# Adding expert results to the output rows in DRAM by accumulating indirect transfers

## The diff under test

Each of the 16 row blocks of `xres` is stored to the output as soon as it is normed, and a spare block of 128 rows is added behind the output's 2048 rows. The gates go to a small DRAM array, and each tile gathers its 128 gates (4 bytes each) beside its token rows. The copies out of PSUM multiply by the gate. GpSimd then adds the tile to the output rows by an indirect transfer that accumulates; each waits until the one before it has landed. Rows without a token go to the spare block. The final gathers, adds and stores are gone.

```diff
+            e.dma_start(out=out_d[t * 128:(t + 1) * 128, :], in_=xres[:, t, :]).then_inc(out_stored.at(t, by=16), 16)
+        e.dma_start(out=out_d[S:S + 128, :], in_=xres[:, 0, :]).then_inc(out_stored.at("spare", by=16), 16)
+        sp.wait_ge(route_v, route_v.no("g2"))
+        e.dma_start(out=g_d.rearrange("(p j) o -> p (j o)", j=32), in_=gk[:]).then_inc(gates_stored.at(by=16), 16)
-        for i, (a, slot) in enumerate(tiles):
-            sp.wait_ge(y_lower, y_lower.no(i))
-            sp.wait_ge(y_upper, y_upper.no(i))
-            e.dma_start(out=y_d[a * 128:(a + 1) * 128, :], in_=yb[i % NY]).then_inc(sent[i % NY].at(i, by=16), 16)
...
             if i >= NH:
                 po.wait_ge(rows_turned, rows_turned.no(i - NH))
+            e.indirect_dma_start(out=gt[:, i:i + 1], out_offset=None, in_=g_d, in_offset=bass.IndirectOffsetOnAxis(ap=idxg[:, a:a + 1], axis=0),
+                                 bounds_check=last_gate, oob_is_err=False).then_inc(got_gate[i % NH].at(i, by=16), 16)
...
+        def scatter(i):
+            a, _ = tiles[i]
+            po.wait_ge(y_lower, y_lower.no(i))
+            po.wait_ge(y_upper, y_upper.no(i))
+            if i >= 1:
+                po.wait_ge(sent[(i - 1) % NY], sent[(i - 1) % NY].no(i - 1))
+            e.indirect_dma_start(out=out_d, out_offset=bass.IndirectOffsetOnAxis(ap=idxs[:, a:a + 1], axis=0), in_=yb[i % NY], in_offset=None,
+                                 bounds_check=last_out, oob_is_err=True, compute_op=ALU.add).then_inc(sent[i % NY].at(i, by=16), 16)
...
+        po.wait_ge(gates_stored, gates_stored.all())
         for i in range(4):
             gather(i)
...
             if i >= 1 and i - 1 + NSLOT < n_sent:
                 po.wait_ge(down_mm, down_mm.no(i - 1, 1))
                 load_dn(i - 1 + NSLOT)
+            if i == 1:
+                po.wait_ge(out_stored, out_stored.all())
+            if i >= 1:
+                scatter(i - 1)
+        scatter(n_sent - 1)
-        for t in range(NT):
-            if t >= 4:
-                po.wait_ge(tail_added, tail_added.no(t - 4, 1))
-            for k in range(2):
-                e.indirect_dma_start(out=tail[2 * (t % 4) + k], out_offset=None, in_=y_d,
...
-                e.activation(out=yb[(i - 1) % NY][:, 0:512], in_=ps[4][:], func=AF.Copy).then_inc(y_lower.at(i - 1), 1)
+                e.activation(out=yb[(i - 1) % NY][:, 0:512], in_=ps[4][:], func=AF.Copy, scale=gt[:, i - 1:i]).then_inc(y_lower.at(i - 1), 1)
...
-                e.tensor_copy(out=yb[(i - 1) % NY][:, 512:1024], in_=ps[5][:]).then_inc(y_upper.at(i - 1), 1)
-        for t in range(NT):
-            dv.wait_ge(got_tail[t % 4], got_tail[t % 4].no(t, 1))
...
-                e.scalar_tensor_tensor(out=xres[:, t, :], in0=tail[2 * (t % 4) + k], scalar=gk[:, 16 * k + t:16 * k + t + 1], in1=xres[:, t, :],
-                                       op0=ALU.mult, op1=ALU.add).then_inc(tail_added.at(t, k), 1)
+                e.tensor_scalar(out=yb[(i - 1) % NY][:, 512:1024], in0=ps[5][:], scalar1=gt[:, i - 1:i], scalar2=None, op0=ALU.mult).then_inc(y_upper.at(i - 1), 1)
```

More of the change, by code:

```diff
@@ L81 @@
 R_IOTA, R_STRI, R_TOK, R_PRI, R_THR, R_LT, R_P = 0, 128, 256, 288, 292, 308, 564
-R_W = 566
+R_W = 568
 def _make_consts():
@@ L101, in _make_route_consts @@
     c[:, R_STRI:R_STRI + 128] = p < np.arange(128)
-    c[:, R_TOK:R_TOK + 32] = np.arange(32) % 16
+    c[:, R_TOK:R_TOK + 32] = np.arange(32)
     c[:, R_PRI:R_PRI + 4] = 4 - np.arange(4)
@@ L107, in _make_route_consts @@
     c[:, R_P + 1:R_P + 2] = p + 1
+    c[:, R_P + 2:R_P + 3] = p + S + 1
     return c
@@ L264, in build_program @@
     rcst_d = din("rcst", [128, R_W])
-    out_d = nc.dram_tensor("out", [S, D], F32, kind="ExternalOutput").ap()
+    out_d = nc.dram_tensor("out", [S + 128, D], F32, kind="ExternalOutput").ap()
     wgu_d = nc.dram_tensor("wgu", [16 * 128, 8192], BF16, kind="Internal").ap()
     wdn_d = nc.dram_tensor("wdn", [16 * 128, 4096], BF16, kind="Internal").ap()
-    y_d = nc.dram_tensor("yrows", [(NTILE - 1) * 128, D], F32, kind="Internal").ap()
+    g_d = nc.dram_tensor("gates", [128 * 32, 1], F32, kind="Internal").ap()
     bt_d = nc.dram_tensor("btline", [128 * 1536], F32, kind="Internal").ap()
@@ L292, in build_program @@
     idxt = sb("idxt", [128, NTILE], mybir.dt.int32)
-    idxy = sb("idxy", [128, 32], mybir.dt.int32)
+    idxg = sb("idxg", [128, NTILE], mybir.dt.int32)
+    idxs = sb("idxs", [128, NTILE], mybir.dt.int32)
+    gt = sb("gt", [128, NTILE])
     gk = sb("gk", [128, 32])
@@ L369, in build_program @@
     xTb = [rsb[i].bitcast(BF16).rearrange("p (c n) -> p c n", n=128) for i in range(2)]
-    tail = [mflat[:, 2048 * i:2048 * (i + 1)].bitcast(F32) for i in range(8)]
     ab = [bta[:, 512 * i:512 * (i + 1)] for i in range(2)]
@@ L461, in build_program @@
     converted = signal("converted")
-    tail_added = signal("tail_added")
+    gates_stored = signal("gates_stored")
     out_stored = signal("out_stored")
@@ L476, in build_program @@
     sent = [signal(f"sent{i}") for i in range(3)]
-    got_tail = [signal(f"got_tail{i}") for i in range(4)]
+    got_gate = [signal(f"got_gate{i}") for i in range(6)]
     start = start_walk()
@@ L669, in pool_program @@
         last_token = e.to_reg(S - 1)
-        last_y = e.to_reg((NTILE - 1) * 128 - 1)
+        last_gate = e.to_reg(128 * 32 - 1)
+        last_out = e.to_reg(S + 127)
         def load_gu(i):
@@ L685, in gather @@
                 po.wait_ge(rows_turned, rows_turned.no(i - NH))
+            e.indirect_dma_start(out=gt[:, i:i + 1], out_offset=None, in_=g_d, in_offset=bass.IndirectOffsetOnAxis(ap=idxg[:, a:a + 1], axis=0),
+                                 bounds_check=last_gate, oob_is_err=False).then_inc(got_gate[i % NH].at(i, by=16), 16)
             e.indirect_dma_start(out=hrow[i % NH], out_offset=None, in_=h_d, in_offset=bass.IndirectOffsetOnAxis(ap=idxt[:, a:a + 1], axis=0),
                                  bounds_check=last_token, oob_is_err=False).then_inc(got_rows[i % NH].at(i, by=16), 16)
+        def scatter(i):
[6 more added lines that the diff above has]
+                                 bounds_check=last_out, oob_is_err=True, compute_op=ALU.add).then_inc(sent[i % NY].at(i, by=16), 16)
+        e.memset(gt[:], 0.0).then_inc(rows_zeroed.at("gates"), 1)
         po.wait_ge(row_turned, row_turned.all())
@@ L724, in pool_program @@
                 load_dn(i - 1 + NSLOT)
-        po.wait_ge(down_mm, down_mm.all())
-        for k in range(NY):
-            po.wait_ge(sent[k], sent[k].all())
-        for t in range(NT):
-            if t >= 4:
-                po.wait_ge(tail_added, tail_added.no(t - 4, 1))
-            for k in range(2):
-                e.indirect_dma_start(out=tail[2 * (t % 4) + k], out_offset=None, in_=y_d,
-                                     in_offset=bass.IndirectOffsetOnAxis(ap=idxy[:, 16 * k + t:16 * k + t + 1], axis=0),
-                                     bounds_check=last_y, oob_is_err=False).then_inc(got_tail[t % 4].at(t, k, by=16), 16)
+            if i == 1:
[3 more added lines that the diff above has]
+        scatter(n_sent - 1)
+        po.wait_ge(sent[(n_sent - 1) % NY], sent[(n_sent - 1) % NY].no(n_sent - 1))
     def pe_program(pe):
@@ L1031, in turn_rows @@
             pe.wait_ge(got_rows[i % NH], got_rows[i % NH].no(i))
+            pe.wait_ge(got_gate[i % NH], got_gate[i % NH].no(i))
             if i >= 1:
@@ L1232, in act_program @@
                     ac.wait_ge(sent[(i - 1) % NY], sent[(i - 1) % NY].no(i - 1 - NY))
-                e.activation(out=yb[(i - 1) % NY][:, 0:512], in_=ps[4][:], func=AF.Copy).then_inc(y_lower.at(i - 1), 1)
-        for t in range(NT):
-            ac.wait_ge(tail_added, tail_added.no(t, 1))
-            e.dma_start(out=out_d[t * 128:(t + 1) * 128, :], in_=xres[:, t, :]).then_inc(out_stored.at(t, by=16), 16)
+                e.activation(out=yb[(i - 1) % NY][:, 0:512], in_=ps[4][:], func=AF.Copy, scale=gt[:, i - 1:i]).then_inc(y_lower.at(i - 1), 1)
     def dve_program(dv):
@@ L1543, in dve_program @@
                         in1=iotab.unsqueeze(1).broadcast_to([128, 16, 128]), op=ALU.is_equal).then_inc(route_v.at("B", 1), 1)
-        e.tensor_scalar(out=tilef, in0=tileb, scalar1=128.0, scalar2=None, op0=ALU.mult).then_inc(route_v.at("start"), 1)
-        after("start")
-        e.tensor_tensor(out=idxy[:], in0=tilef, in1=rowb, op=ALU.add).then_inc(route_v.at("idxy"), 1)
         dv.wait_ge(table_mm, table_mm.all())
         tp, tk = ps[2][:, 0:NTILE], ps[2][:, NTILE:2 * NTILE]
+        second, spare, gidx = RU[:, 368:368 + NTILE], RU[:, 448:448 + NTILE], RT[:, 448:448 + NTILE]
         e.tensor_scalar(out=where, in0=tk, scalar1=128.0, scalar2=-1.0, op0=ALU.mult, op1=ALU.add).then_inc(route_v.at("where0"), 1)
@@ L1552, in dve_program @@
         after("where0")
-        e.tensor_tensor(out=where, in0=where, in1=tp, op=ALU.add).then_inc(route_v.at("where"), 1)
```

(22 more changed lines are left out.)

## What the kernel has to compute

```python
def hierarchical_moe(h, w_gr, b_gr, w_er, b_er, w_gate, w_up, w_down):
    t = h.reshape(-1, d)                       # 2048 tokens of 1024 on each core
    ...                                        # top-1 of 4 groups, then top-2 of its 4 experts
    gates = jnp.sum(jax.nn.one_hot(eid, N_EXPERTS, dtype=jnp.float32) * w[..., None], axis=1)
    y = jnp.zeros_like(t)
    for e in range(N_EXPERTS):                 # 16 experts, inner width 512
        a = jax.nn.silu(t @ w_gate[e]) * (t @ w_up[e])
        y = y + gates[:, e:e + 1] * (a @ w_down[e])
    return y.reshape(b, s_len, d)

x = x + hierarchical_moe(rms_norm(x, norm_ffn_g[l]), ...)
```

## Where the time went without the edit

| | |
|---|---|
| median of 3 runs | 1275.28 us (1271.86 to 1283.59) |
| span of the profiled execution, slowest of 8 cores | 1270.9 us |
| spans of the 8 cores | 1253.8 to 1270.9 us |
| PE, DVE, ACT, POOL busy over the span | 81%, 41%, 48%, 18% |
| 1050 to 1100 us: PE busy, DMA share, GB/s | 47.31 us, 0.72, 243 |
| 1100 to 1150 us: PE busy, DMA share, GB/s | 47.15 us, 0.82, 276 |
| 1190 to 1230 us: PE busy, DMA share, GB/s | 0.00 us, 0.99, 310 |
| 1230 to 1271 us: PE busy, DMA share, GB/s | 0.00 us, 0.86, 294 |

### Its profile

One profiled execution on the slowest core, in us unless ns is written; L12 is line 12 of the kernel. 1 busy time (PEld: TensorE's weight loads), 2 busy tenths in 40 slices (PEclk: granted clock), 3 DMA queues, 4 the chain that ended last, 5 costly groups with the idle time before them and its releaser, 6 DMA issues.

```text
span 1270.9 us, 20426 instructions; the slowest of 8 cores (1253.8 to 1270.9 us)
## 1 busy us (share of the span) xinstructions
PE 1024.6 (81%) x7133; PEld 540.1 (42%) x7133; DVE 526.3 (41%) x872; ACT 605.3 (48%) x969; POOL 228.9 (18%) x269
## 2 busy tenths in 40 slices
PE   2999999998989889877999789815898999999100
PEld 1455445454556556543444235412344444444000
DVE  1444434345533533535554347771222222222345
ACT  2456888676758768642444653302233333333000
POOL 1011000000000000000000000016344444441442
PEclk9899999999989999988999889957999999999655
DMA  9594996567789999999967501139978796886798
GB/s 216 120 201 80 120 125 110 101 120 156 107 154 122 131 123 121 132 110 132 110 83 89 77 1 67 68 107 315 326 246 278 241 315 198 274 297 205 222 314 289
DMA packets 51714, 209.74 MB, mean 165 GB/s; under 512 B 14717, under 2 KB 15517, under 8 KB 39584
## 3 DMA queue, kind: packets, MB, share of 16 engines
q0 software_dynamic: 33568, 149.23, 61.6%
q1 hardware_dynamic: 15408, 50.37, 12.1%
q10 hardware_dynamic: 2640, 8.85, 1.7%
HBM read 332.92 MB, written 88.34 MB: 331 GB/s over the span
## 4 chain that ended last, share of the span: by engine, by line
PE 66%; DMA 16%; DVE 8%; issue 5%; ACT 3%; POOL 2%; DVEq 0%; ACTq 0%; SPq 0%; POOLq 0%
PE ps L1050 10%; PE ps L819 9%; PE ps L910 8%; PE ps L933 8%; PE ps L1074 5%; DMA mixT<-yrows,idxy 4%; PE ps L958 4%; DMA aux<-wgu,idxw 4%; PE ps L881 3%; PE ps L792 3%; PE ps L886 3%; DMA big<-x 3%; PE ps L889 2%; DMA big<-wvp 2%; DMA big<-wgu,idxw 2%
## 5 line engine op out<-in xcount | busy, mean ns | idle before, releaser
L1153 ACT ACTIVATE et<-ps 128x1024 bf16<-128x1024 f32 x240 | 209.3, 898 | 86.6 <-PE ps L886 40.8
L910 PE MATMUL ps<-big,et 128*128 128x129 bf16 x1632 | 137.1, 225 | 19.9 <-DVE aux L1361 19.4
L933 PE MATMUL ps<-wrall,mixT 128*128 128x512 bf16 x512 | 123.1, 394 | 12.4 <-DVE big L1395 8.5
L910 PEld LDWEIGHTS ps<-big,et 128*128 128x128 bf16 x1632 | 102.6, 100 | 51.6 <-issue 50.4
L819 PE MATMUL ps<-mixT,wrall 128*128 128x512 bf16 x512 | 120.6, 379 | 1.5 <-DVE big L1334 1.5
L1091 ACT ACTIVATE et<-big 128x1024 bf16<-128x1024 f32 x50 | 52.8, 1056 | 112.5 <-DVE big L1395 95.5
L1217 ACT ACTIVATE rs<-ps 128x1024 bf16<-128x1024 bf16 x47 | 48.2, 1024 | 94.7 <-PE ps L1035 93.0
L933 PEld LDWEIGHTS ps<-wrall,mixT 128*128 128x128 bf16 x512 | 50.3, 101 | 74.3 <-issue 22.1
L1334 DVE SCALAR_TENSOR_TENSOR big<-ps,par_sb,rs 128x512 bf16<-128x512 f32 x64 | 48.0, 751 | 80.5 <-ACT rs L1141 80.4
L1561 DVE COPY bt<-ps 128x512 bf16<-128x512 bf16 x47 | 19.9, 424 | 146.2 <-PE ps L1058 140.3
L1226 ACT ACTIVATE sq<-ps 128x512 bf16<-128x512 f32 x47 | 28.1, 597 | 102.6 <-PE ps L1050 91.4
(11 more groups left out here) (224 smaller groups left out, 1719.3 us busy)
## 6 DMA issues: line engine op xcount, KB each, us to landing
wgu<-w_exp POOLq DMA_DIRECT2D x32, 1024.0 KB, 18.7
big<-x SPq DMA_DIRECT2D x32, 512.0 KB, 12.6
wdn<-w_exp POOLq DMA_DIRECT2D x16, 1024.0 KB, 22.0
yrows<-big SPq DMA_DIRECT2D x32, 512.0 KB
out<-big ACTq DMA_DIRECT2D x16, 512.0 KB
yrows<-kTc SPq DMA_DIRECT2D x15, 512.0 KB
wrall<-wqk POOLq DMA_DIRECT2D x16, 256.0 KB, 9.7
hrows<-aux SPq DMA_DIRECT2D x16, 256.0 KB, 2.0
```

The lines of the kernel that those rows point to most:

```text
L910: m = e.matmul(acc(c, t), lhsT=et[:, c, (i - i0) * 128:(i - i0 + 1) * 128], rhs=vaug[:, j, PAIRS[p][c], 0:129], start=(j == 0 and (t == 0 ...
L933: i = e.matmul(ps[u % ring], lhsT=mixT[:, c, t * 128:(t + 1) * 128], rhs=wsl[:, c, :], start=(c == 0), stop=(c == 7))
L1153: e.activation(out=et[:, :, 0:ncol], in_=psS[k % 2][:, :, 0:ncol], func=AF.Exp).then_inc(exp_done.at(p, n), 1)
```

## Measured

The kernel now needs 3.2% more time.

| | before | after |
|---|---|---|
| median | 1275.12 us (4 runs, 1271.86 to 1283.59) | 1315.2 us (4 runs, 1312.51 to 1320.12) |
| ratio | | 1.0324, 95% interval 1.027 to 1.0379 |
| profiled span, slowest core | 1270.9 us | 1310.9 us (core 2) |
| median span of cores 0 to 3, of cores 4 to 7 | 1263.2, 1260.5 us | 1308.0, 1298.7 us |

The kernel became 3.2% slower.

What follows compares the result with a forecast made beforehand. TensorE was taken to pace the loop before, at 6.35 us a tile, and scatters waiting for each other and for weights after. 1275 - 83 (removed phase) + 106 (loop) = 1298 us; predicted 1297 us, range 1221 to 1390.

Steps and rivals of the forecast that it cites:

- The removed phase: Behind the expert loop, from 1181.95 us: last store, gathers, adds and output stores, 89 us, go; gain 83 us.
- The single scatter at the end: After the loop one accumulating transfer remains, estimated at some 6 us.
- The moved output stores: Output stores move to the norm and routing, where transfers are nearly idle, and cost nothing.
- GpSimd needs 6.3 us a tile for five issues: In the loop, five indirect issues 1.26 us apart take 6.3 us, just the tile's 6.35 us.
- An accumulate doubles its share of the transfers: In the loop, accumulates also read their rows; if doubled, engines have 178 + 126 = 304 us of work for 297 us.
- 6.5 us a tile without weights: In the loop, each scatter waits for the last: 1.3 us issue, 3.2 transfer, 2 landing; 305 us in all.
- 7 us for each of 14 fetches: In the loop, scatters stand behind some 14 weight loads, 7 us each, as three result buffers cover only part.
- The sum of 403 us for the loop: Serial scatters and weight loads together make the loop 403 us against 297; loss 106 us.
- The way to the other side: In the loop, accumulates and loads overlap well, only bytes count: 339 us instead of 310, time 1221 us.

## Review

### Why the prediction was right, and which terms were off

In the kernel after and in most of the experiments four of the eight cores showed late signals of TensorE; "undisturbed cores" are the other four, and their figures are median spans of the profiled execution. The measured time is 1315 us. Forecast were 1297 us with a range of 1221 to 1390 us, and a loss, with a chance of 0.53. The direction and the main mechanism, scatters that wait for each other behind weights, were right; that the time came so near is in part luck, as steps 3 and 5 show. Step by step:

1. **The removed phase is worth 83 us: right.** With no wait between scatters, no gate gathers and plain writes, the kernel is back at TensorE's 6.35 us a tile for most of the loop (6.40 to 6.53 us in the mean on undisturbed cores), and these cores (0 to 3) had a median span of 1184.7 us, against 1267.4 us for the same cores of the kernel before on the same chip: 83 us. The single scatter at the end took 6.1 us (issue at 1304.83 us, end at 1310.9 us), as estimated.

2. **The moved output stores cost nothing: held.** The gate gather of the first tile was issued at 862.07 us, 0.9 us after VectorE had made its indices, and no wait for an output store or the gates' store stands in the chain before it. The first expert matmul began at 864.9 to 875.4 us on the eight cores, against 861.2 to 869.4 us before, 2 us later in the median.

3. **GpSimd needs 6.3 us a tile for five issues, just what TensorE leaves: under-sized, and put at nothing though it had weight.** An accumulating scatter holds GpSimd 1.62 us, not 1.0, and scatter to scatter without a wait for a landing took 7.20 and 7.36 us. So there was no room in which a landing could be waited out. With the gate gathers removed the time fell from 1315 to 1299 us (1298.7 to 1282.0 us on undisturbed cores). With the later weight fetches skipped GpSimd's issues alone made a stretch of the critical chain, at 7.2 to 7.55 us a tile. Only once no scatter waited for the one before did removing the gate gathers change next to nothing on undisturbed cores (1216.9 to 1216.7 us, on two chips): there the DMA engines were full. What the five issues cost with plain scatters and no wait was not measured.

4. **An accumulate doubles its share of the transfers: right.** 4 KB packets of the software queue took some 370 ns in the mean when they added and 175 ns when they only wrote, 2.1 times. In the loop and its end the queue had 344 us of work, against the 304 us worked out. With the waits gone this fills the engines (101.5% of 300 us against 72.3%) and costs 32 us. The Trainium skill, Collectives: The Full Stack, in "The bandwidth ceiling: the fold count and why AG ≠ RS ≠ AR", says of ring collectives of four ranks that the adding one needs two source reads where the copying one needs one, and so has about half the rate, a measured ratio of 1.93; the packets here are near it.

5. **6.5 us a tile without weights, and 7 us for each of 14 fetches: the terms that were mis-sized, in opposite directions.** A scatter alone was right (5.75 to 6.30 us), but the tile around it wasn't that short: with all later weight fetches skipped the tiles came 7.5 us apart on undisturbed cores, 345 us for 46, not 305. The landings weren't what took it, with a median of 6.1 us on core 4, but GpSimd's issues of step 3. The fetches then cost 56 us there, not 98. The sum of 403 us for the loop met 412 us on the slowest core (892.5 to 1304.8 us; 390 to 413 us on the undisturbed ones) because the two errors cancelled. So the forecast time is better than its parts.

6. **The way to the other side, that only bytes count and the time is 1221 us,** is near what the undisturbed cores do when the serial wait goes: with the scatters going to three arrays in turn, they had 1216.9 us. The slowest core still had 1268 us. The kernel as changed has the wait.

**The main cause** is the wait of each scatter for the landing of the one before. It stands in the program of GpSimd, whose five issues already take 7.2 us of each tile, where TensorE gives one every 6.35 us; and the landing itself stands in the same queue with the weights, and is longer for adding: landings of 11.1 to 11.8 us in the loop had 2.1 to 2.4 MB of weights under way, the last four, of 5.75 to 6.30 us, next to none (0.06 MB during the first). On undisturbed cores a scatter took 6.9 to 9.3 us in the median from issue to landing, 13.2 us at most, and GpSimd stood idle for landings 74 to 94 us. Taking this wait alone away gave 82 us back there (1298.7 to 1216.9 us) and brought the slowest core's median from 1315 to 1268 us, level with before.

As an account of the undisturbed cores, each set against the same cores of the kernel before on its own chip: -83 (the phase) + 32 (adding, as transfer work) + 6 (the gate gathers) + 82 (the serial wait) = +37 us, from 1261.5 to 1298.7 us. It closes because each run differs from the next by one edit; what it shows is the size of each step in this order. In another order the sizes differ: removing the gate gathers was worth 17 us while the wait was there, and plain scatters 64 us, not 32. The 6 us are the least certain, as the two runs between which they stand were on different chips: measured straight they are 0.2 us. The chip of the kernel after is not on record.

The wait is there because two tiles may hold the same token. The Trainium skill, DMA: Bandwidth & Descriptors, in "Rules for kernel authors", says that nothing holds the bytes between an accumulate's read and its write, so that another write that lands in between is lost, and to wait for the earlier transfer's semaphore. That was not tried here.

### What to carry to other kernels

A phase behind the loop that costs 89 us can be cheaper than the same bytes inside it, if there they form a chain: before, each result store was independent and a buffer came free whenever it landed; after, one landing had to follow another. Price such a chain by the latency from issue to landing under load, with whatever stands ahead in the same queue, add what the waiting engine has to do besides, and compare the sum with the loop's own period, not with the bandwidth. If results must be added in DRAM, giving successive transfers different targets takes the chain away, at the price of adding the targets together at the end; the runs with three arrays leave that addition out, so its cost is not in their times and was not measured. Count an adding packet as two.

### What had not been expected

- **Late signals of TensorE on four of the eight cores.** In the run with three arrays, on core 1, the copies that follow TensorE's transposes waited though the transposes' rows had ended, in the chain and in the waits from 870 to 1310 us:

```profile
1051.81 6.21 another core or an unknown queue
...
1068.36 6.28 another core or an unknown queue
```

```profile
ACT rs L1231 <- remote: 99.2, 19, 7.0
```

  The eight transposes stand at 1052.85 us with 0.61 us in the trace (the end is modelled), and the copy that waits for their semaphore was released at 1058.02 us. It was so on cores 0 to 3, where tiles came 7.5 to 8.0 us apart, and not on cores 4 to 7 of the same execution (6.9 to 7.3 us); on the other chip it was cores 4 to 7. With only the gate gathers left out it was rare (one such wait each on cores 0 and 2), yet with three arrays and no gate gathers it was back. No run isolated what does it, and it stays open; the sizes of the causes above are taken from cores that don't show it.

- **TensorE's clock.** Before, the granted clock in the loop was 1.00 (2.4 GHz) from 900 to 1150 us; after, it was 0.91 from 960 to 1040 us and 0.94 from 1120 to 1200 us, a mix of stretches at 2.4 and 1.2 GHz. From 1043.5 to 1046.9 us it was 0.50, after TensorE had stood 2.12 us, and from 1050.3 to 1057.1 us again, towards the end of 4.64 us without a matmul. The eight matmuls of a down group took 3.33 us in the first of these stretches, against 1.89 us from 1058.73 us on, and a gate or up matmul from the slot `wrall` 423 ns in the mean of the loop against 379 before. That belongs to the price of the waits and wasn't in the sum.

- **An adding scatter costs GpSimd 1.62 us to issue, a plain one 1.03 us**, and the other indirect issues 1.0 us.
